# Reordering the half-by-half handover between a layer's last product group and the next layer in a fused two-block forward pass

### What is the reference?

```python
def rms_normalize(x):
    xf = x.astype(jnp.float32)
    xf = xf * lax.rsqrt(jnp.mean(xf * xf, axis=-1, keepdims=True) + EPS)
    return xf.astype(x.dtype)

def first_block(x, ...):
    for i in range(DEPTH):
        h = rmsnorm(x, norm_g[i, 0]) * (1.0 + scale) + shift
        y = short_conv_mixer(h, ...) if i % N_MIXERS == 0 else ssd_mixer(h, ...)
        x = x + gate * rmsnorm(y, norm_g[i, 1])
        h = rmsnorm(x, norm_g[i, 2]) * (1.0 + scale) + shift
        y = swiglu_ffn(h, f_w_in[i], f_w_out[i])
        x = x + gate * rmsnorm(y, norm_g[i, 3])
```

### What does the change do?

Four things are changed together. (1) On TensorE, the second token half of the last group runs over the row tiles k outermost and both column blocks m inside, instead of one block after the other; subs_done is signalled as each sub-group's tiles are through, and the sums over y*y are begun after k = 0 and completed for half 0 after k = 1 (before: begun at k = 2 and completed at k = 5 of the first block); the sum for half 1 is begun at k = 5. (2) The splits of the next weights move: on ScalarE the first goes ahead of the squares of x, the second behind two of them and ahead of the squares of y's second half, the third behind the first h_high pair; on VectorE the first goes behind the first x_added of half 0 and the second behind the last of half 0. The rounding of the small dt weights (r = 2) moves later on both. (3) In pair(), the four sums of x*x of half 1 stand after k = 1, 3, 4, 5 instead of 1, 3, 5, 6. (4) On ScalarE, the copy out of PSUM of the first SSD group goes ahead of ssd_head.

```diff
--- before.py
+++ after.py
@@ -854,25 +854,26 @@
                 ln_table()
                 y_squares(g, r, 0)
                 y_rstd(r, 0)
+                advance(g + 2, last_free(g) + 1)
+                x_squares(r, 0, 0)
+                x_squares(r, 0, 1)
+                advance(g + 2, last_free(g) + 2)
+                y_squares(g, r, 1)
+                x_squares(r, 0, 2)
+                x_squares(r, 0, 3)
+                y_rstd(r, 1)
+                x_rstd(r, 0)
+                x_squares(r, 1, 0)
                 if r == 2:
                     act.wait_ge(s("ssd_in"), 80)
                     V.send(A(wdt_hi[:, :, :], wdt[:, :, :], ACT.Copy), s("wdt_hi_ready"))
-                x_squares(r, 0, 0)
-                x_squares(r, 0, 1)
-                y_squares(g, r, 1)
-                advance(g + 2, last_free(g) + 1)
-                x_squares(r, 0, 2)
-                x_squares(r, 0, 3)
-                y_rstd(r, 1)
-                advance(g + 2, last_free(g) + 2)
-                x_rstd(r, 0)
-                x_squares(r, 1, 0)
-                advance(g + 2)
                 for a in range(4):
                     h_high(r, 0, 2 * a)
                     h_high(r, 0, 2 * a + 1)
                     if a < 3:
                         x_squares(r, 1, a + 1)
+                    if a == 0:
+                        advance(g + 2)
                 x_rstd(r, 1)
                 for i in range(DT):
                     h_high(r, 1, i)
@@ -1137,8 +1138,6 @@
                     mid_high(G, g, tmp[:, :, :], mid_hi[:, 2 * j:2 * j + 2, :])
                 elif k == "ssd_x":
                     n = j - 1
-                    if j == 0:
-                        ssd_head()
                     if n >= 0:
                         if n:
                             ssd_norm(n - 1)
@@ -1150,6 +1149,8 @@
                         act.wait_ge(s("conv_ready"), 2 * n + 2)
                     act.wait_ge(*done)
                     V.send(A(pre[:, :, 3:], banks, ACT.Copy), free)
+                    if j == 0:
+                        ssd_head()
                 elif k == "ssd_bc":
                     n = j - 1
                     if n >= 0:
@@ -1375,14 +1376,12 @@
                     ahead_ = y_scaled(0, a + 1) if a < 3 else None
                     x_added(r, 0, a, scaled)
                     scaled = ahead_
-                advance(g + 2, last_free(g) + 1)
-                if r == 2:
-                    dve.wait_ge(s("wdt_hi_ready"), 1)
-                    V.send(TN(wdt_lo[:, :, :], wdt[:, :, :], wdt_hi[:, :, :].bitcast(F32), ALU.subtract), s("dt_low"))
+                    if a == 0:
+                        advance(g + 2, last_free(g) + 1)
+                advance(g + 2, last_free(g) + 2)
                 dve.wait_ge(s("rstd_ready"), 4 * r - 1)
                 V.settle()
                 scaled = y_scaled(1, 0)
-                advance(g + 2, last_free(g) + 2)
                 x_added(r, 1, 0, scaled)
                 dve.wait_ge(s("rstd_ready"), 4 * r)
                 V.settle()
@@ -1397,6 +1396,9 @@
                         x_added(r, 1, a + 1, scaled)
                     if a == 0:
                         advance(g + 2, last_free(g) + 4)
+                    if (r, a) == (2, 2):
+                        dve.wait_ge(s("wdt_hi_ready"), 1)
+                        V.send(TN(wdt_lo[:, :, :], wdt[:, :, :], wdt_hi[:, :, :].bitcast(F32), ALU.subtract), s("dt_low"))
                 dve.wait_ge(s("rstd_ready"), 4 * r + 1)
                 V.settle()
                 for i in range(DT):
@@ -2454,13 +2456,15 @@
                 if a == 3:
                     ins.then_inc(s("sums_ready"), 1)
 
-            def half_products(G, o, q, k, k0, m, h):
+            def half_products(G, o, q, k, k0, m, h, start=None):
                 hi, lo = srcs[G.get("src", "h")]
                 cols_ = slice(P * m, P * m + P)
                 wh, wl = w_hi[:, q % 4, k - k0, cols_], w_lo[:, q % 4, k - k0, cols_]
-                mm(o, wh, hi[:, k, halves[h]], start=k == 0, stop=False)
-                mm(o, wh, lo[:, k, halves[h]], start=False, stop=False)
-                return mm(o, wl, hi[:, k, halves[h]], start=False, stop=k == G["nk"] - 1)
+                mm(o, wh, hi[:, k, halves[h]], start=k == 0 if start is None else start, stop=False,
+                   skip_group_check=start is not None and m == 1)
+                mm(o, wh, lo[:, k, halves[h]], start=False, stop=False, skip_group_check=start is not None and m == 1)
+                return mm(o, wl, hi[:, k, halves[h]], start=False, stop=k == G["nk"] - 1,
+                          skip_group_check=start is not None and m == 1)
 
             def half_tokens(g, q, k, k0, t):
                 o = pj[:, 2 * (g % 2) + t % 2, 256 * (t // 2):256 * (t // 2) + 256]
@@ -2474,20 +2478,23 @@
                 for q, _, _ in G["subs"]:
                     pe.wait_ge(s("hi_ready"), q + 1)
                     pe.wait_ge(s("lo_ready"), q + 1)
-                for h in range(2):
-                    for m in range(2):
-                        for q, k0, k1 in G["subs"]:
-                            for k in range(k0, k1):
-                                ins = half_products(G, half_bank(g, h)[:, m, :], q, k, k0, m, h)
-                                if (h, m, k) == (1, 0, 2):
-                                    y_sum_begun(r, 0)
-                                    y_sum_begun(r, 1)
-                                elif (h, m, k) == (1, 0, 5):
-                                    y_sum(r, 0)
-                            if h and m:
-                                ins.then_inc(s("subs_done"), 1)
-                    if h == 0:
-                        ins.then_inc(s("half_done"), 1)
+                for m in range(2):
+                    for q, k0, k1 in G["subs"]:
+                        for k in range(k0, k1):
+                            ins = half_products(G, half_bank(g, 0)[:, m, :], q, k, k0, m, 0)
+                ins.then_inc(s("half_done"), 1)
+                for q, k0, k1 in G["subs"]:
+                    for k in range(k0, k1):
+                        for m in range(2):
+                            ins = half_products(G, half_bank(g, 1)[:, m, :], q, k, k0, m, 1, k + m == 0)
+                        if k == k1 - 1:
+                            ins.then_inc(s("subs_done"), 1)
+                        if k == 0:
+                            y_sum_begun(r, 0)
+                        elif k == 1:
+                            y_sum(r, 0)
+                        elif k == 5:
+                            y_sum_begun(r, 1)
 
             def pair(g, r):
                 pe.wait_ge(*read_out(g - 1))
@@ -2515,8 +2522,8 @@
                     pe.wait_ge(s("h_ready"), nth(r, 0, k))
                     part(g + 1, k, 0)
                     part(g + 2, k, 0)
-                    if k in (1, 3, 5, 6):
-                        x_sum(r, 1, (k + 1) // 2 if k == 6 else k // 2)
+                    if k in (1, 3, 4, 5):
+                        x_sum(r, 1, (0, 1, 2, 3)[(1, 3, 4, 5).index(k)])
                 for k in range(DT):
                     pe.wait_ge(s("h_ready"), nth(r, 1, k))
                     part(g + 1, k, 1)
```

### What did one profiled run look like?

One profiled execution on the slowest core, in us unless ns is written; L12 is line 12 of the kernel. 1 busy time (PEld: TensorE's weight loads), 2 busy tenths in 40 slices (PEclk: granted clock), 3 DMA queues, 4 the chain that ended last, 5 costly groups with the idle time before them and its releaser, 6 DMA issues.

```text
span 2696.1 us, 30502 instructions
## 1 busy us (share of the span) xinstructions
PE 2459.9 (91%) x11896; PEld 1968.5 (73%) x11896; DVE 1614.7 (60%) x1975; ACT 1229.3 (46%) x1354; POOL 185.5 (7%) x182
## 2 busy tenths in 40 slices
PE   3999999999899999699999989989969999999868
PEld 2788888888777787488888888768746666666646
DVE  6776764555567737554323355444268988888843
ACT  1323322223355535433222244443248888888832
POOL 1001000001000000010000010000013222222010
PEclk6999999999999999799999999999969999999979
DMA  7553455543122222012232232122349999999831
GB/s 266 186 183 131 142 178 178 171 151 102 48 63 63 78 78 79 32 63 88 92 102 94 94 98 79 47 71 97 132 159 389 399 399 402 400 402 399 332 121 55
DMA packets 256251, 447.77 MB, mean 166 GB/s; under 512 B 13936, under 2 KB 222732, under 8 KB 230796
## 3 DMA queue, kind: packets, MB, share of 16 engines
q1 hardware_dynamic: 247052, 416.84, 43.3%
q0 software_dynamic: 5344, 18.09, 2.0%
q10 hardware_dynamic: 3744, 11.27, 1.1%
HBM read 429.40 MB, written 16.78 MB: 165 GB/s over the span
## 4 chain that ended last, share of the span: by engine, by line
PE 71%; DMA 11%; DVE 8%; ACT 6%; issue 4%; POOL 0%; ACTq 0%; SPq 0%; POOLq 0%; DVEq 0%
PE pj L2023 18%; PE pj L2025 17%; PE pj L2024 17%; DMA eraw<-in_w_dram 9%; ACT ew_hi L992 3%; DVE ew_lo L1668 2%; PE pj L2461 2%; PE pj L2463 1%; PE pj L2462 1%; PE M L2013 1%; PE M L2122 1%; DVE acc L1308 1%; PE M L2222 1%; PE M L2453 1%; PE M L2223 1%
## 5 line engine op out<-in xcount | busy, mean ns | idle before, releaser
L1320 DVE TENSOR_TENSOR w_lo<-raw,w_hi 128x1024 fp32r<-128x1024 f32 (+1 forms) x300 | 354.9, 1215 | 479.8 <-ACT w_hi L809 479.0
L2023 PE MATMUL pj<-h_hi,w_hi 128*128 128x512 f32 x1488 | 599.8, 403 | 24.7 <-DVE w_lo L1320 15.0
L2024 PE MATMUL pj<-h_lo,w_hi 128*128 128x512 f32 x1488 | 583.5, 392 | 0.0
L2025 PE MATMUL pj<-h_hi,w_lo 128*128 128x512 f32 x1488 | 583.5, 392 | 0.0
L1668 DVE TENSOR_TENSOR ew_lo<-eraw,ew_hi 128x2048 fp32r<-128x2048 f32 x198 | 451.7, 2288 | 68.8 <-ACT ew_hi L992 66.3
L992 ACT ACTIVATE ew_hi<-eraw 128x2048 fp32r<-128x2048 f32 x198 | 378.5, 1913 | 63.4 <-PE pj L2231 26.3
L809 ACT ACTIVATE w_hi<-raw 128x1024 fp32r<-128x1024 f32 (+1 forms) x300 | 298.8, 1036 | 214.2 <-PE pj L2025 151.1
L2023 PEld LDWEIGHTS pj<-h_hi,w_hi 128*128 128x128 f32 x1488 | 282.4, 190 | 92.7 <-issue 34.9
L2025 PEld LDWEIGHTS pj<-h_hi,w_lo 128*128 128x128 f32 x1488 | 281.7, 189 | 60.8
L2024 PEld LDWEIGHTS pj<-h_lo,w_hi 128*128 128x128 f32 x1488 | 282.3, 190 | 58.5 <-issue 2.2
L2222 PE MATMUL M<-ew_hi,xgT 128*128 128x512 f32 x528 | 212.6, 403 | 1.9 <-DVE xgT L1673 1.9
(11 more groups left out here) (464 smaller groups left out, 3530.5 us busy)
## 6 DMA issues: line engine op xcount, KB each, us to landing
eraw<-in_w_dram SPq DMA_DIRECT2D x198, 1024.0 KB, 11.8
raw<-in_ada_w_dram SPq DMA_DIRECT2D x48, 1024.0 KB, 5.1
raw<-in_f_w_in_dram SPq DMA_DIRECT2D x44, 1024.0 KB, 5.0
raw<-in_w_in_dram SPq DMA_DIRECT2D x20, 1024.0 KB, 5.1
raw<-in_f_w_out_dram SPq DMA_DIRECT2D x16, 1024.0 KB, 5.1
raw<-in_m_w_in_dram SPq DMA_DIRECT2D x16, 1024.0 KB, 5.3
raw<-in_a_w_in_dram SPq DMA_DIRECT2D x12, 1024.0 KB, 5.1
y_rows<-ytok ACTq DMA_DIRECT2D x33, 256.0 KB, 6.3
```

Of the source, the lines that this page charges most:

```text
L1320: V.send(TN(w_lo[:, q % 4, 0:z - b, :], raw[:, n % 3, b - s0:z - s0, :], w_hi[:, q % 4, 0:z - b, :].bitcast(F32), ALU.subtract), s("lo_rea ...
L2023: mm(o, wh, hi[:, k, :], start=k == 0, stop=False)
L2024: mm(o, wh, lo[:, k, :], start=False, stop=False)
L2025: ins = mm(o, wl, hi[:, k, :], start=False, stop=k == G["nk"] - 1)
```

### How long did it take before?

| | |
|---|---|
| measured time, median of 3 | 2697.58 us (2696.09 to 2698.09) |
| profiled execution: its time, span | 2697.86 us, 2696.1 us |
| TensorE busy | 2459.9 us, 91% |
| VectorE busy | 1614.7 us, 60% |
| ScalarE busy | 1229.3 us, 46% |
| chain that ended last | TensorE 71%, DMA 11%, VectorE 8%, ScalarE 6% |
| granted TensorE clock, mean | 0.959 |

### Did it help?

The edit hardly moved the run time (-0.39%).

The changed kernel takes 2689.32 us (median of 7 runs, 2683.03 to 2690.71) against 2698.09 us before: ratio 0.9961, 95% interval 0.9951 to 0.9971. Run a second time, beside other kernels, it took 2687.56 us against 2697.76 us, ratio 0.9965 (0.9951 to 0.9979). It is faster by 9 to 10 us, 0.4%.

The account below looks back on a forecast made before the run. TensorE's two waits at each of four handovers were taken as the time to win: 4.8 plus 4.5 us, less 1 us for the third split, so 2697.6 - 8.3 = 2689.3 us, between 2681 and 2696.5.

Parts of the forecast that it names:

- the first wait: TensorE's wait for the first tile of the new h at each handover, 19.2 us in four; forecast 4.8 us less.
- the start of half 1: TensorE's second wait at each handover; with the last x*x sum one tile earlier, nearly all of 4.5 us goes.
- the third split: Third VectorE weight split at handovers 2 and 4 waits for ScalarE, about 1.8 us each; 1 us taken off.
- The SSD copy: Copy of the first SSD group ahead of ssd_head: moves nothing on the path, as VectorE's decay chain holds it.
- The slow start after the first wait: TensorE's matmuls after the first wait of a handover still take 0.41 us each; expected to stay so.
- The way to the other side: VectorE lacks room for the early split; x*x sums slip 9.1 us over four handovers against 4.5 gained: 2702.2 us; slower 0.05.

### Why was the prediction right in its sum, and where a step was off?

The change was forecast to bring 8.3 us, to 2689.3 us; it brought 8.8 and, measured again, 10.2 us. The main cause is what was forecast: TensorE stands still 15.6 us at the four layer handovers instead of 25.3 us, 9.7 us less, and the number of products is the same. The parts bear this out within the noise. The four sums of x*x moved alone took 4.5 us of waits and 6.2 us of time off the kernel before; the other three parts without them took 5.8 us of waits and 3.1 us of time, and in a comparison in the same rounds 5.3 us of waits and 4.0 us of time.

That the sum came so close is in part luck, as its errors had both signs. By the waits, the first wait shrank by 6.7 us where 4.8 were forecast, the start of half 1 brought the forecast 4.5 us, the third split cost 0.5 us where 1 was taken off, and 1.0 us of new waits in the sums was not in the forecast at all.

**The wait at the start of token half 1.** It was forecast that nearly all of 4.5 us would go because the last sum of x*x stands one tile earlier. All of it went. This move alone, put into the kernel before, took the time from 2697.76 to 2691.59 us, and taken out of the changed kernel brought the waits back, 3.5 and 1.0 us, and the time to 2694.60 us. It is 4.5 of the 9.7 us, and a two-line edit.

**The first wait.** It was forecast that the VectorE split would find a place while VectorE waits for TensorE, and that the wait would shrink by 4.8 us in all (1.0, 1.3, 1.0 and 1.5). The mechanism was right: with the orders of ScalarE and VectorE put back the wait went from 12.5 to 19.2 us again, its value before. The size was off: the wait shrank by 6.7 us, at the four handovers from 4.56, 5.11, 4.56 and 4.96 us to 2.98, 3.28, 2.98 and 3.22 us. What the sum left out stands just ahead of it: the squares of x and those of y's second half now follow splits on ScalarE, and TensorE's sums wait 2.6 us instead of 1.6; with the orders of ScalarE and VectorE put back it is 1.7 us. Part of the first wait was thus moved, not removed, and what remains, 5.7 us, is 0.9 us more than the forecast.

**The price of the third split.** VectorE was forecast to wait 1.8 us for ScalarE at handovers 2 and 4, with 1 us of it felt by TensorE. It waits 1.64 us, and TensorE 0.33 and 0.22 us. With the third ScalarE split back ahead of h_hi the first wait grew by 0.85 and 0.45 us and both short waits were gone, 0.7 us more of waits in all. How much of the price belongs to the split stays open: the two short waits were missing too in a kernel with the split as changed and the sums of x*x put back, where the first product at handover 2 took 0.55 us instead of 0.35.

**The SSD copy.** Moving the copy out of PSUM of the first SSD group ahead of ssd_head was forecast to change nothing on the path, as the decay chain of VectorE holds it. TensorE's waits for split weights behind handover 2 are 5.6 + 2.1 = 7.7 us before and 7.3 us after. The copy was not put back alone, so neither its worth nor the reason given is shown by itself.

**The slow start after the first wait.** The matmuls behind it took 0.41 us each before, and this was forecast to stay. That was too simple. In the profiled executions the granted clock over the same stretches of 50, 100, 55 and 55 us at the handovers was 0.93, 0.91, 0.94 and 0.97 before and 0.97, 0.95, 0.94 and 0.97 after: it rose at two of the four. With a span of 2681.3 us at a mean clock of 0.963 the profiled execution after is the fastest of the twelve runs of its kernel, 14.8 us below the one before (2696.1 us at 0.959); the median of the runs shows 8.8. The mean clock over all runs is the same (0.9618 and 0.9617), so it gives no sign that the clock carries the gain. The Trainium skill says in TensorE: Matmul & The Clock Gate, Part 1, that how many matmuls run at the lower clock differs from run to run of one kernel; the runs agree, with spans of the changed kernel from 2681.3 us at 0.963 to 2688.9 us at 0.960.

**The way to the other side** was that VectorE has no room for the early split and all sums of x*x slip. It did not happen, because TensorE's tile by tile order frees the first weight sub-group early: ScalarE waits 0.50 us for it and VectorE not at all, and VectorE still stands 0.59 us until TensorE's group ends. With TensorE's order put back and the splits left early, ScalarE waited 1.95 us and VectorE 0.92 us at handover 2, and the waits at the handovers came to 21.7 us, 6.1 us more. So by the waits the three orders belong together: the tile by tile order without the early splits removes nothing, and the early splits without it gain nothing (20.9 and 21.7 us, against 20.8 us with the sums of x*x moved alone). In time this is not shown.

**What stays open.** The kernel with TensorE's order put back and the splits left early took only 2689.62 us, no more than the changed kernel within the noise, though it waits 6.1 us longer. In its profiled execution a higher clock at handovers 2 and 3 gives back 5.3 us by estimate. But that execution is 7.2 us longer than the changed kernel's, so it does not explain the equal medians. Mean clocks do not explain the 6.2 us of the kernel with the sums of x*x moved alone either: its waits shrank by 4.5 us and its mean clock was lower than before (0.9602 against 0.9614). Runs of one kernel lie 3 to 12 us apart, and effects under about 3 us are shown here by their waits, not by their times.

Part of that spread lies behind the handovers. The first product at handover 4 starts at 1577.73 us before the change and at 1563.01 and 1562.94 us in two executions of the changed kernel, about 14.8 us earlier; 8.9 us of that are waits, and the other 5.9 us I put down to the clock in these executions, as an estimate. From there to the end, where the change takes 0.8 us of waits away, the three executions need 1118.4, 1118.3 and 1121.9 us.

### What carries over to other kernels?

At a handover, put work that only has to be done some time (here the weight splits) where its engine waits anyway, free its buffer early enough that it can start there, and place a sum that ends a chain as early as its inputs allow, with enough independent products behind it to cover the chain: here two tiles, 24 matmuls 0.12 us apart or 2.9 us, over a chain of 2.6 us from the last sum to h_lo (handover 1 of the changed kernel). The Trainium skill, Perfetto Trace Analysis, Optimization Strategy, gives the same order of work: find the gaps of the engine that bounds the stage, see what they wait for, and make that start sooner; here it gave 9.7 us of 25.3 us. When single runs differ by as much as the change is worth, compare those waits, the time at which the last changed stretch ends, and medians of many runs, before one profiled span is believed.

### What did the runs show of the hardware that was not expected?

Whether the clock falls at a wait of about 3 us is not told by the lengths of the waits alone. At handover 3 of the kernel with TensorE's order put back and the splits left early, TensorE waited 0.39, 1.60, 0.34 and 2.97 us, and the granted clock stayed at 1.00 over 55 us. In the changed kernel it waited 0.43, 0.73, 0.34 and 2.98 us there, also in four pieces, and the clock was 0.94 in both of its profiled executions; before the change, with 0.30, 0.20 and 4.56 us, it was 0.94 too. At handover 1 the first two kernels, with waits of 0.39, 1.60 and 2.97 us and of 0.74, 0.34 and 2.98 us, both had 0.97 over 50 us. So that waiting cut into pieces keeps the clock up is not shown. The mean clock of one kernel also differs between executions: the changed kernel's twelve runs span 2683.03 to 2690.71 us with mean clocks from 0.963 down to 0.960.
